# Where the dense products stand in a step of a fused scan and projection stage: three runs of three instead of three, one, two and three

## The chip, the cores and the metric

The kernel runs on one core of a Trainium2 chip. The time is the device time of one execution in microseconds (us). Five engines work side by side, each through its own list of instructions: TensorE (PE, with its weight loads shown apart as PEld), VectorE (DVE), ScalarE (ACT), GpSimd (POOL) and SyncE (SP, which issues most transfers). They meet through semaphores.

## The reference

One encoder layer over two request batches (1024 and 512 tokens, 1536 in all, 1024 channels, all in float32): a norm, a combined input projection, an RWKV-7 mixer (8 heads of 64, both directions) beside an HGRN2 mixer (4 heads of 128, both directions), an output projection, and a mixture of 32 experts. The part that matters here is the RWKV-7 recurrence and the HGRN2 columns of the input projection:

```python
def step(S, inp):                      # RWKV-7, one token
    r_t, w_t, k_t, v_t, kk_t, b_t = inp
    sa = jnp.einsum('dbhvk,dbhk->dbhv', S, -kk_t)
    S = S * w_t[..., None, :] + sa[..., None] * b_t[..., None, :] + v_t[..., None] * k_t[..., None, :]
    y_t = jnp.einsum('dbhvk,dbhk->dbhv', S, r_t)
    return S, y_t
...
u = jnp.einsum('btd,dc->btc', h, w_in[i])
y_b = _hgrn2_mixer(u, lb_all[:, i], hgrn_gnorm_w[i])
```

## The kernel before, in words

The stage concerned is `mix_rwkv_project_hgrn`. It does two things at once. The RWKV recurrence is cut into 48 chunks of 32 tokens, which must follow each other, because each chunk starts from the state that the last one left. Each chunk takes many small matmuls (tiles of 32x32, 64x64 or 64x32) with work of ACT and DVE between them. Between these small matmuls the same PE list holds the HGRN part of the input projection: 54 units (18 column blocks by 3 spans of 512 tokens), each 8 dense matmuls of 128x128 by 512 columns that add up in one PSUM bank (`pp`, two banks in turn, `project`, L1130). A profile shows each float32 matmul as two records, so 432 dense products are 864 records.

The order is written out by hand. A loop runs over 50 steps; step `it` works on three chunks at once: `a = it` (front: scores and the first powers of a triangular matrix), `b = it - 1` (the other powers), and `c = it - 2` (back: the state). The 2 first steps have no `c`, the 2 last no `a`. On PE a step is, in words of the code:

- `right(c)` (L1173, L1178), then 3 dense products, then power `I2` of `b` (L1160, into `m_ps_b`)
- `solve(c)` (L1187, L1190); its last matmul marks `UO`. ACT waits for `UO` and copies the result `u` from PSUM into `vz`, in four instructions (L1306), the last of which marks `u`
- `scores(a)` (L1150), then **1 dense product**
- `grow(c)` (L1199, L1203): it first waits for `u`, since it multiplies by `vz`; its last matmul marks `MO`, for which DVE waits to make the new state (L1428, L1431)
- power `I3` of `b` (L1160), then **2 dense products**
- power `I0` of `a` (L1158), which waits for `P0` of DVE (L1436); `P0` comes after ACT's `m0` (L1316) and after the new state
- 3 dense products, then `I4` (L1163) and `I1` (L1160, into `m_ps_a`)

`sent(step, run)` numbers the products: 9 in each of the first 32 steps, 8 in the others, whose first run is one shorter (2, 1, 2, 3). `done_in(step, lo, hi)` lists the units whose last product lies between two such positions; ACT reads a finished unit out of its PSUM bank (`unit`, L1259 to L1272) at a place in its own list that follows that position. A bank is filled again two units later.

Of the kernel before, what the change touches and what calls it, by code (L numbers as in the profile page):

```python
# [120 lines left out]
class Kernel:  # L121
# [751 lines left out]
    def mix_rwkv_project_hgrn(self, spent):  # L873
# [14 lines left out]
        RATE = 9  # L888
        FULL = UNITS * KT - (RATE - 1) * (CHUNKS + 2)
        with ExitStack() as ctx:  # L890
# [75 lines left out]
            def place(k, s, turned=False):  # L966

                first = SPANS * sum(2 if q == 1 else 1 for _, q in COLS[:k])
                return first + (2 * s + turned if COLS[k][1] == 1 else s)

            def sent(step, run):

                return RATE * step + run if step < FULL else RATE * FULL + (RATE - 1) * (step - FULL) + max(run - 1, 0)
# [5 lines left out]
            def done_in(step, lo, hi):  # L979

                out = []
                for n in range(UNITS):
                    k, s = divmod(n, SPANS)
                    for at, turned in ((KT * n + KT - 1, False), (KT * n + KT + 3, True)):
                        if sent(step, lo) <= at < sent(step, hi) and (not turned or COLS[k][1] == 1):
                            out.append((at, k, s, turned))
                return [o[1:] for o in sorted(out)]

            def whole(m):

                return ends(COLS.index((m // 2, 2 + m % 2)) * SPANS + SPANS - 1)

            def steps():

                for c in range(-2, CHUNKS):
                    yield c, c < CHUNKS - 2, -1 <= c < CHUNKS - 1, c >= 0

            nc.clear_and_free_semaphores(spent)
            with nc.Block() as block:  # L999
# [115 lines left out]
                def _(eng):  # L1115
# [3 lines left out]
                    def project(it, lo, hi):  # L1119

                        for p in range(sent(it, lo), sent(it, hi)):
                            n, c = divmod(p, KT)
                            k, s = divmod(n, SPANS)
                            if n >= UNITS:
                                return
                            if c == 0:
                                ko, so = divmod(n - 2, SPANS)
                                self.waits(eng, (w_loaded[k % 3], (k // 3 + 1) * 16) if s == 0 else None,
                                           act_h.at("unit", place(ko, so, COLS[ko][1] == 1)) if n >= 2 else None)
                            last = nc.tensor.matmul(pp[n % 2][:], wcol[(k + 2) % 3][:, c], self.hT[:, c, span(s)], start=c == 0,  # L1130
                                                    stop=c == KT - 1)
                            if c == KT - 1:
                                last.then_inc(*pe_h.inc("unit"))
                            ki, si = divmod(n - 1, SPANS)
                            if c == 3 and COLS[ki][1] == 1:
                                self.waits(eng, act_h.at("unit", place(ki, si)))
                                for i in range(SPAN // P):
                                    last = nc.tensor.transpose(pp[1 - n % 2][:, i * P:(i + 1) * P],
                                                               iraw[si][:, i * P:(i + 1) * P], self.ident[:])
                                last.then_inc(*pe_h.inc("unit"))  # L1140
# [66 lines left out]
                    for c, has_a, has_b, has_c in steps():  # L1207
                        it, a, b = c + 2, c + 2, c + 1
                        if has_c:
                            right(c)  # L1210
                        project(it, 0, 3)
                        if has_b:
                            self.waits(eng, dve_a.at("turn2", b))
                            power(ps_b, b % 2, 2).then_inc(*pe_b.inc("I2"))
                        if has_c:
                            solve(c)
                        if has_a:
                            scores(a)
                        project(it, 3, 4)
                        if has_c:  # L1220
                            grow(c)
                        if has_b:
                            self.waits(eng, dve_b.at("turn3", b))
                            power(ps_b, b % 2, 3).then_inc(*pe_b.inc("I3"))
                        project(it, 4, 6)
                        if has_a:
                            self.waits(eng, dve_a.at("P0", a))
                            power(ps_a, a % 2, 0).then_inc(*pe_a.inc("I0"))
                        project(it, 6, 9)
                        if has_b:  # L1230
                            self.waits(eng, dve_b.at("turn4", b))
                            power(ps_b, b % 2, 4).then_inc(*pe_b.inc("I4"))
                        if has_a:
                            self.waits(eng, dve_a.at("turn1", a))
                            power(ps_a, a % 2, 1).then_inc(*pe_a.inc("I1"))

                @block.scalar
                def _(eng):
# [10 lines left out]
                    def rows(a, w):  # L1249
                        nc.scalar.activation(kbt[a % RING][:, w::2], ps_s[:, w, :, 2 * CH:], ACT.Copy  # L1250
                                             ).then_inc(*act_a.inc(f"T{w}"))
# [41 lines left out]
                    for c, has_a, has_b, has_c in steps():  # L1293
                        it, a = c + 2, c + 2
                        if has_c:
                            self.waits(eng, pe_c.at("R", c))
                            nc.scalar.activation(rs[:].rearrange("p (i w) v -> p w i v", w=2), ps_ru, ACT.Copy
                                                 ).then_inc(*act_c.inc("r"))
                        for k, s, turned in done_in(it, 0, 3):
                            unit(k, s, turned)  # L1300
                        if has_c:
                            self.waits(eng, pe_c.at("UO", c))
                            for q in range(P // CH):
                                d = q % 2
                                out = vz[c % 2][quad[q], d * PAIRS:(d + 1) * PAIRS].rearrange("p (i w) v -> p w i v", w=2)
                                last = nc.scalar.activation(out, ps_ru[quad[q]], ACT.Copy)  # L1306
                            last.then_inc(*act_c.inc("u"))
                        if has_a:
                            self.waits(eng, pe_s.at("S", a))
                            rows(a, 1)  # L1310
                            self.waits(eng, dve_a.at("mask0", a))
                            rows(a, 0)
                            self.waits(eng, dve_a.at("mask1", a))
                            for q in range(P // CH):
                                d = q % 2
                                last = nc.scalar.activation(m0[quad[q]], sm[a % RING][quad[q], d * PAIRS:(d + 1) * PAIRS, 0:CH],  # L1316
                                                            ACT.Copy)
                            last.then_inc(*act_a.inc("m0"))
                        for k, s, turned in done_in(it, 3, 4):
                            unit(k, s, turned)  # L1320
                        for m in range(2 * PAIRS):
                            if it == whole(m) + 1:
                                logs(m)
                            if it == whole(m) + 3:
                                exps(m, 0)
                                exps(m, 1)
                            if it == whole(m) + 4:
                                exps(m, 2)
                                decays(m)
                        if has_c:  # L1330
                            self.waits(eng, dve_c.at("grown", c), (out_stored, 16 * 2 * (c // 4 - 1)) if c >= 8 else None)
                            nc.scalar.activation(by_way(oacc[c // 4 % 2])[:, :, :, c % 4 * CH:(c % 4 + 1) * CH], ps_o,
                                                 ACT.Copy).then_inc(*act_c.inc("O"))
                        for k, s, turned in done_in(it, 4, RATE):
                            unit(k, s, turned)

                @block.vector
# [1409 lines left out]
```

## Time and profile before

| | us |
|---|---|
| median of 3 runs | 2459.87 |
| lowest and highest | 2453.34, 2466.22 |
| profiled execution | 2454.77 |
| its span | 2453.0 |
| PE busy, share of the span | 2298.1, 94% |
| DVE, ACT, POOL busy | 1029.8, 704.9, 401.1 |
| dense products of the stage (L1130): first start, busy | 489.3, 428.4 |

The span is what lies between the first and the last recorded instruction. "Busy" of PE joins overlapping records, and the ends of matmuls are modelled, so the starts are what one should read. The fused stage runs from about 482 to 1250 us.

### The profile page before, as it was taken

How to read it: one execution, taken by the hardware profiler on the slowest of the kernel's cores; microseconds unless marked ns; L12 is line 12 of the kernel's file. 1: busy time of each engine (PE TensorE's matmuls, PEld its weight loads, DVE VectorE, ACT ScalarE, POOL GpSimd, SP SyncE). 2: the span in 40 equal slices, each digit the busy share in tenths (PEclk: the TensorE clock that was granted, in tenths of full speed). 3: DMA queues.
4: the chain of work that ended last, by engine and by line, in shares of the span. 5: the costliest groups of instructions: out<-in, count | busy, mean ns of one | idle time of the engine just before them, and what ended most of it. 6: DMA issues, size and time to landing. Idle time of an engine off the chain costs nothing. (4 is left out here: it accounts for less than half of the span.)

```text
span 2453.0 us, 64850 instructions
## 1 busy us (share of the span) xinstructions
PE 2298.1 (94%) x28182; PEld 1520.8 (62%) x28182; DVE 1029.8 (42%) x2157; ACT 704.9 (29%) x1398; POOL 401.1 (16%) x504
## 2 busy tenths in 40 slices
PE   7989999899999999999968899997799999999997
PEld 4444444356556666556647756664688888888883
DVE  3236767633554644645647534444111111111115
ACT  4134545433544453534512112221000000000003
POOL 0012222200000000000011000002543433333331
PEclk9999999999999999999988899998899999999999
DMA  4113434533343343432358333242899999999996
GB/s 136 34 48 121 135 133 144 185 68 87 88 107 89 90 114 72 115 98 65 105 186 287 112 108 112 78 157 76 309 326 356 335 356 332 359 352 340 363 315 223
DMA packets 351772, 436.49 MB, mean 178 GB/s; under 512 B 164512, under 2 KB 283440, under 8 KB 343344
## 3 DMA queue, kind: packets, MB, share of 16 engines
q1 hardware_dynamic: 335168, 397.94, 47.6%
q0 software_dynamic: 14256, 35.04, 5.6%
q8 instruction: 191, 3.13, 0.5%
q10 hardware_dynamic: 2112, 0.01, 0.1%
q14 instruction: 45, 0.37, 0.0%
HBM read 329.87 MB, written 102.93 MB: 176 GB/s over the span
## 5 line engine op out<-in xcount | busy, mean ns | idle before, releaser
L1130 PE MATMUL m_ps_pp<-hT,r_wcol 128*128 128x512 f32 x864 | 428.4, 621 | 9.0 <-PEq L348 9.0
L489 PE MATMUL r_pp<-hT,r_wcol 128*128 128x512 f32 x720 | 314.2, 596 | 9.3 <-DMA r_wcol<-in_w_in_dram 8.0
L2602 PE MATMUL e_ps_gu<-e_xT,e_wg 128*128 128x128 f32 x2048 | 236.8, 277 | 18.3 <-DVE e_xT L2677 18.3
L489 PEld LDWEIGHTS r_pp<-hT,r_wcol 128*128 128x128 f32 x720 | 136.2, 191 | 177.6 <-issue 166.1
L2602 PEld LDWEIGHTS e_ps_gu<-e_xT,e_wg 128*128 128x128 f32 x2048 | 234.1, 194 | 18.8 <-DVE e_xT L2677 18.8
L2602 PEld LDWEIGHTS e_ps_gu<-e_xT,e_wu 128*128 128x128 f32 x2048 | 233.6, 192 | 14.8 <-issue 14.8
L1130 PEld LDWEIGHTS m_ps_pp<-hT,r_wcol 128*128 128x128 f32 x864 | 148.7, 191 | 140.0 <-issue 129.1
L2602 PE MATMUL e_ps_gu<-e_xT,e_wu 128*128 128x128 f32 x2048 | 233.8, 275 | 0.0
L2611 PE MATMUL e_ps_y<-e_wd,e_hid 128*128 128x512 f32 x512 | 225.1, 592 | 1.1 <-DVE e_hid L2691 1.1
L2055 PE MATMUL o_ps_out<-o_wout,y 128*128 128x512 f32 x384 | 178.6, 610 | 5.0 <-DVE y L2261 5.0
L2684 DVE TENSOR_SCALAR e_y<-e_ps_y,e_row 128x512 f32<-128x512 f32 x32 | 24.0, 751 | 337.8 <-PE e_ps_y L2611 305.0
L2611 PEld LDWEIGHTS e_ps_y<-e_wd,e_hid 128*128 128x128 f32 x512 | 94.8, 190 | 108.5 <-issue 108.5
L2447 POOL DMA_INDIRECT e_x<-h,e_idx x140 | 136.5, 975 | 60.9 <-issue 32.1
L2650 ACT ACTIVATE e_silu<-e_ps_gu 128x512 f32<-128x512 f32 x32 | 19.1, 597 | 424.9 <-PE e_ps_gu L2602 410.8
L1838 POOL MEMSET g_mask<- 128x256 f32 x1 | 0.3, 311 | 758.0 <-POOLq L999 758.0
L1306 ACT ACTIVATE m_v<-m_ps_x 32x256 f32<-32x256 f32 x192 | 72.0, 375 | 168.7 <-PE m_ps_x L1190 167.0
L2055 PEld LDWEIGHTS o_ps_out<-o_wout,y 128*128 128x128 f32 x384 | 71.8, 197 | 78.6 <-issue 78.6
L2691 DVE TENSOR_TENSOR e_hid<-e_ps_gu,e_silu 128x512 f32<-128x512 f32 x32 | 22.1, 692 | 213.0 <-PE e_ps_gu L2602 213.0
L728 POOL TENSOR_TENSOR r_spans<-r_spans 128x512 f32<-128x512 f32 x24 | 41.8, 1761 | 385.8 <-DVE r_spans L818 385.8
L1616 POOL DMA_INDIRECT slots<-q_token,dest x24 | 24.9, 1039 | 349.8 <-issue 175.2
L2646 ACT ACTIVATE e_y<-e_ps_y,e_row 128x512 f32<-128x512 f32 x32 | 22.0, 687 | 204.7 <-PE e_ps_y L2611 186.2
L2677 DVE STREAM_TRANSPOSE e_xT<-e_x 128x1024 f32<-128x1024 f32 x33 | 67.2, 2035 | 21.6 <-DMA e_x<-h,e_idx 21.0
(354 smaller groups left out, 3348.9 us busy)
## 6 DMA issues: line engine op xcount, KB each, us to landing
e_wg<-in_moe_w_gate_dram SPq DMA_DIRECT2D x32, 2048.0 KB
e_wu<-in_moe_w_up_dram SPq DMA_DIRECT2D x32, 2048.0 KB, 14.6
e_wd<-in_moe_w_down_dram SPq DMA_DIRECT2D x32, 2048.0 KB
r_wcol<-in_w_in_dram SPq DMA_DIRECT2D x35, 512.0 KB, 5.6
ar<-r_ar SPq DMA_DIRECT2D x24, 512.0 KB, 2.7
kb<-r_kb SPq DMA_DIRECT2D x24, 512.0 KB, 2.7
m_ar<-ar SPq DMA_DIRECT2D x48, 256.0 KB, 4.9
m_kb<-kb SPq DMA_DIRECT2D x48, 256.0 KB, 3.9
```

The lines of the kernel that those rows point to most:

```text
L489: last = nc.tensor.matmul(pp[k % SPANS][:], wcol[q][:, c], self.hT[:, c, s * SPAN:(s + 1) * SPAN], start=c == 0, stop=c == KT - 1)
L728: nc.gpsimd.tensor_tensor(gx[d][:], gi[d][:], sg[d][:], ALU.subtract).then_inc(*pool_aux.inc(f"gx{d}"))
L1130: last = nc.tensor.matmul(pp[n % 2][:], wcol[(k + 2) % 3][:, c], self.hT[:, c, span(s)], start=c == 0, stop=c == KT - 1)
L1306: last = nc.scalar.activation(out, ps_ru[quad[q]], ACT.Copy)
L1616: self.nc.gpsimd.indirect_dma_start(self.slots, bass.IndirectOffsetOnAxis(ap=self.dest[k][:, t:t + 1], axis=0), self.token[k][:, t], None) ...
L2055: last = nc.tensor.matmul(ps_out[:, h * SPAN:(h + 1) * SPAN], y[:, k, tile(FINISHED[n])], wout[:, k, h * SPAN:(h + 1) * SPAN], start=k == ...
L2447: self.nc.gpsimd.indirect_dma_start(self.e_x[u][:, g], None, self.h2.rearrange("t (q e) -> (t q) e", q=4), bass.IndirectOffsetOnAxis(ap=se ...
L2602: last = nc.tensor.matmul(ps[:, q * P:(q + 1) * P], w[u][:, c, q * P:(q + 1) * P], xT[u][:, c * P:(c + 1) * P], start=c == 0, stop=c == KT ...
L2611: last = nc.tensor.matmul(ps_y[:, n * 512:(n + 1) * 512], hid[u][:, q * P:(q + 1) * P], wd[u][:, q, n * 512:(n + 1) * 512], start=q == 0, ...
L2677: nc.vector.transpose(xT[u][:].rearrange("p (c g j) -> p g c j", g=4, j=CH), x[u][:].rearrange("p g (i c) -> p g c i", c=KT)).then_inc(*dv ...
L2684: return nc.vector.tensor_scalar(y[u][:, 512:], ps_y[:, 512:], gate[u], None, ALU.mult)
L2691: made = nc.vector.tensor_tensor(hid[u][:], ps_u, silu[:], ALU.mult)
```

## The change

The single dense product between `scores` and `grow` moves behind `I3`, where it joins the two that stand there. The runs of a step are then 3, 3, 3 (in the later steps 2, 3, 3) instead of 3, 1, 2, 3. On ACT, the reading of a unit that ends with that product moves to the place where the units of the later products are read.

```diff
                         if has_a:
                             scores(a)
-                        project(it, 3, 4)
                         if has_c:
                             grow(c)
                         if has_b:
                             self.waits(eng, dve_b.at("turn3", b))
                             power(ps_b, b % 2, 3).then_inc(*pe_b.inc("I3"))
-                        project(it, 4, 6)
+                        project(it, 3, 6)
                         if has_a:
                             self.waits(eng, dve_a.at("P0", a))
...
                             last.then_inc(*act_a.inc("m0"))
-                        for k, s, turned in done_in(it, 3, 4):
-                            unit(k, s, turned)
                         for m in range(2 * PAIRS):
...
                                                  ACT.Copy).then_inc(*act_c.inc("O"))
-                        for k, s, turned in done_in(it, 4, RATE):
+                        for k, s, turned in done_in(it, 3, RATE):
                             unit(k, s, turned)
```

On PE, the middle of a step (chunk `c` = 12), from `solve` (L1187) to the last run of dense products; there a row's "x16" counts matmuls. Before:

```order
L1187 MATMUL m_ps_x<-m_rs,m_xt 32x64 x16
L1190 MATMUL m_ps_x<-m_ar,m_state 64x32 x16
L1150 MATMUL m_ps_s<-m_ar,m_kb 64x128 x16
L1130 MATMUL m_ps_pp<-hT,r_wcol 128x512
L1199 MATMUL m_ps_x<-m_v,m_kbt 64x64 x16
L1203 MATMUL m_ps_x<-m_sm,m_v 64x32 x16
L1160 MATMUL m_ps_b<-m_px,m_pw 32x64 x16
L1130 MATMUL m_ps_pp<-hT,r_wcol 128x512 x2
L1158 MATMUL m_ps_a<-m_m,m_pw 32x32 x16
```

and now:

```order
L1187 MATMUL m_ps_x<-m_rs,m_xt 32x64 x16
L1190 MATMUL m_ps_x<-m_ar,m_state 64x32 x16
L1150 MATMUL m_ps_s<-m_ar,m_kb 64x128 x16
L1199 MATMUL m_ps_x<-m_v,m_kbt 64x64 x16
L1203 MATMUL m_ps_x<-m_sm,m_v 64x32 x16
L1160 MATMUL m_ps_b<-m_px,m_pw 32x64 x16
L1130 MATMUL m_ps_pp<-hT,r_wcol 128x512 x3
L1158 MATMUL m_ps_a<-m_m,m_pw 32x32 x16
```

The product between L1150 and L1199 is gone, and L1199 follows the scores directly; the run behind `I3` has three.

On PE, the last step of the stage, which has no scores. Before:

```order
L1187 MATMUL m_ps_x<-m_rs,m_xt 32x64 x16
L1190 MATMUL m_ps_x<-m_ar,m_state 64x32 x16
L1130 MATMUL m_ps_pp<-hT,r_wcol 128x512
L1199 MATMUL m_ps_x<-m_v,m_kbt 64x64 x16
L1203 MATMUL m_ps_x<-m_sm,m_v 64x32 x16
L1130 MATMUL m_ps_pp<-hT,r_wcol 128x512 x5
```

and now:

```order
L1187 MATMUL m_ps_x<-m_rs,m_xt 32x64 x16
L1190 MATMUL m_ps_x<-m_ar,m_state 64x32 x16
L1199 MATMUL m_ps_x<-m_v,m_kbt 64x64 x16
L1203 MATMUL m_ps_x<-m_sm,m_v 64x32 x16
L1130 MATMUL m_ps_pp<-hT,r_wcol 128x512 x6
```

Here `grow` follows `solve` with nothing between them, and all six products of the step's rest stand behind it.

On ACT, one of the five steps in which a unit ends with the moved product (chunk `c` = 14, the turned copy L1262). Before:

```order
L1250 ACTIVATE m_kbt<-m_ps_s 128x4x64 x2
L1316 ACTIVATE m_m<-m_sm 32x128 x4
L1262 ACTIVATE h_vst<-m_ps_pp 128x512
L1332 ACTIVATE m_oacc<-m_ps_x 128x2x4x32
L1272 ACT_TABLE_LOAD
```

and now (three lines are gone from the file, so these lines have numbers lower by one, or by three below the second edit):

```order
L1249 ACTIVATE m_kbt<-m_ps_s 128x4x64 x2
L1315 ACTIVATE m_m<-m_sm 32x128 x4
L1329 ACTIVATE m_oacc<-m_ps_x 128x2x4x32
L1261 ACTIVATE h_vst<-m_ps_pp 128x512
L1271 ACT_TABLE_LOAD
```

The unit's copy now stands behind the copy of the chunk's output (`m_oacc`), which waits for DVE's first half of the new state.

## Rows read from the trace of the kernel before

**Rows 1.** The page's parts 1 and 2: busy times, slices, granted clock.
```profile
PE 2298.1 (94%) x28182; PEld 1520.8 (62%) x28182; DVE 1029.8 (42%) x2157; ACT 704.9 (29%) x1398; POOL 401.1 (16%) x504
...
PE   7989999899999999999968899997799999999997
...
PEclk9999999999999999999988899998899999999999
```

**Rows 2.** Busy time by stretch, the 46 full steps of the fused stage.
```profile
520.00:1228.00 708.00, 700.17 (x18570) 425.26 (x18574) 365.74 (x1031) 322.53 (x735) 0.00 (x0) 1.00 0.36 92
```

**Rows 3.** PE in order of time, chunk 19's step: start, length in us, line, records.
```profile
814.24 2.84 PE L1130 MATMUL m_ps_pp<-hT,r_wcol 128*128 128x512 f32 x6
817.02 0.65 PE L1160 MATMUL m_ps_b<-m_px,m_pw 32*32 32x64 f32 x32
...
818.94 0.23 PE L1190 MATMUL m_ps_x<-m_ar,m_state 64*64 64x32 f32 x2
819.00 1.07 PE L1150 MATMUL m_ps_s<-m_ar,m_kb 64*64 64x128 f32 x30
820.00 1.12 PE L1130 MATMUL m_ps_pp<-hT,r_wcol 128*128 128x512 f32 x2
821.05 0.69 PE L1199 MATMUL m_ps_x<-m_v,m_kbt 64*64 64x64 f32 x32
...
822.12 0.65 PE L1160 MATMUL m_ps_b<-m_px,m_pw 32*32 32x64 f32 x32
822.70 1.98 PE L1130 MATMUL m_ps_pp<-hT,r_wcol 128*128 128x512 f32 x4
824.61 0.45 PE L1158 MATMUL m_ps_a<-m_m,m_pw 32*32 32x32 f32 x32
824.99 2.84 PE L1130 MATMUL m_ps_pp<-hT,r_wcol 128*128 128x512 f32 x6
```

**Rows 4.** ACT and DVE in order of time, same step.
```profile
819.21 1.53 ACT L1306 ACTIVATE m_v<-m_ps_x 32x256 f32<-32x256 f32 x4 [1.49 <-PE m_ps_x L1190]
...
821.65 1.26 ACT L1316 ACTIVATE m_m<-m_sm 32x128 f32<-32x128 f32 x4 [0.22 <-DVE m_sm L1358]
...
822.98 0.69 DVE L1431 TENSOR_TENSOR m_state<-m_grown,m_decay 128x512 f32<-128x512 f32 x1
823.59 0.30 DVE L1436 STREAM_TRANSPOSE m_pw<-m_m 128x128 f32<-128x128 f32 x1
```

**Rows 5.** Waits from 489 to 1250 us: engine, line, released by, us, times, longest.
```profile
PEld m_ps_x L1199 <- ACT m_v L1306: 36.9, 47, 1.4
PEld m_ps_b L1163 <- issue: 35.8, 48, 0.8
...
PE m_ps_x L1199 <- ACT m_v L1306: 1.2, 2, 0.6
PE m_ps_x L1199 <- issue: 1.1, 2, 0.8
```

**Rows 6.** PE and ACT in order of time, chunk 46's step, without scores.
```profile
1229.71 1.12 PE L1130 MATMUL m_ps_pp<-hT,r_wcol 128*128 128x512 f32 x2
1231.41 0.69 PE L1199 MATMUL m_ps_x<-m_v,m_kbt 64*64 64x64 f32 x32 [0.58 <-ACT m_v L1306]
...
1229.83 1.54 ACT L1306 ACTIVATE m_v<-m_ps_x 32x256 f32<-32x256 f32 x4 [3.53 <-PE m_ps_x L1190]
```

**Rows 7.** Line L1306 alone: duration in ns, least, median, most.
```profile
L1306 ACT ACTIVATE m_v<-m_ps_x x192: 373/375/377, 525.3 to 1243.7; 32x256 f32<-32x256 f32 x192
```

**Rows 8.** Busy time by stretch: length, PE, PEld, DVE, ACT, POOL; clock; DMA share, GB/s.
```profile
1200.00:1400.00 200.00, 163.40 (x2329) 128.47 (x2326) 113.45 (x228) 55.21 (x112) 20.71 (x37) 0.86 0.60 190
...
1302.00:1305.20 3.20, 0.65 (x6) 0.56 (x6) 3.20 (x3) 0.00 (x0) 1.26 (x1) 1.00 0.97 326
1305.30:1315.50 10.20, 9.27 (x95) 7.88 (x96) 7.54 (x17) 2.82 (x6) 1.44 (x1) 0.50 0.75 264
1352.00:1376.00 24.00, 21.57 (x308) 20.68 (x307) 17.12 (x30) 4.78 (x9) 0.00 (x0) 1.00 0.50 154
```

## The prediction

> **What bounds the kernel now.** I read the page's busy times and slices first. PE is busy 94% of the span, and in the slices of the fused stage it stands at 9 throughout, at a full granted clock [rows 1]. The busy times by stretch say it more sharply: over the 46 full steps from 520 to 1228 us PE is busy 700.17 of 708 us, clock 1.00 [rows 2]. So in this stage whatever lengthens the PE list lengthens the kernel, and at most 7.8 us of idle time could swallow anything. The question is only what the moved product does to the PE list, which I read from the list itself, in order of time [rows 3].
>
> There the starts are what to read. A run of three dense products takes 814.24 to 817.02, that is 2.78 us. The single one takes 820.00 to 821.05, 1.05 us, and the run of two takes 822.70 to 824.61, 1.91 us. So a product costs 0.86 us, and each run 0.19 us on top (a changeover, where the small tiles must wait for the wide pipeline to empty). One run fewer promises 1.05 + 1.91 - 2.78 = 0.18 us, and this is the visible gain of the change.
>
> The second thing to see is what the single product hides. `grow` (L1199) needs ACT's four copies of `u`. They start at 819.21, right behind the last matmul of `solve` (818.94), and last 1.53 us, so they end at 820.74 [rows 4]. The scores are over at 820.00, where the single product starts, and `grow` starts at 821.05 [rows 3]. The copies are ready 0.31 us before `grow` starts, and 0.74 us after the scores have ended. The single product stands exactly in that hole.
>
> A caution on the list of waits: it charges 36.9 us in 47 waits of L1199's weight loads to ACT [rows 5]. Nearly all of it is no wait for ACT. After a dense run every first small weight load shows the same 0.76 us (L1163, which waits for nobody, has 35.8 us in 48 waits [rows 5]). Of the matmuls themselves only two waited for ACT, 1.2 us in all: they are the two last steps [rows 5, 6].
>
> **The change, part by part.**
>
> *`grow` loses its cover, in 46 steps.* The copies of `u` do not move: they wait for `solve`, which stands where it stood, and each copy takes 373 to 377 ns in all 192 cases, whatever PE does beside it [rows 7]. How soon `grow` starts behind them is shown by the last steps, where PE already waits: the copies end at 1229.83 + 1.54 = 1231.37, `grow` starts at 1231.41, 0.04 us later [rows 6]. So in the full step `grow` will start at 820.78 instead of 821.05, 0.27 us earlier, after a PE idle of about 0.7 us.
>
> *The run behind `I3` grows from two to three products*, from 1.91 to 2.78 us: 0.86 us more by the 0.86 per product. Together a step becomes 0.86 - 0.27 = 0.59 us longer. The same said the other way: the saved changeover is worth 0.19 us, the new hole costs 0.78 us (820.00 to 820.78). Over 46 steps this is 27.1 us.
>
> *Two steps lose less.* In two steps PE started `grow` late for reasons of its own ("issue", 1.1 us in all [rows 5]); there that delay would fall into the new wait: -1.1 us.
>
> *The two last steps* have no scores. There `grow` already waits for ACT and will start at the same moment, behind a longer idle; the product that filled part of the wait comes on top afterwards: 2 x 0.86 = 1.7 us.
>
> *The two first steps* have no `grow`. In the first the two runs already stand together; in the second only `I3` stands between them: -0.19 us once.
>
> *What is late next.* `MO` comes 0.27 us earlier, so DVE's new state is earlier too. `I0` waits for `P0`, which ends at 823.59 + 0.30 = 823.89 [rows 4], now before `I0` at 824.61 [rows 3]; `I0` moves to 825.20, so its cover only grows. `I4` and `I1` stand behind a run of three as before. The next `right` needs the state, finished at 823.67, more than 4 us ahead. Nothing turns late. Transfers are issued at fixed places and gain time in a longer step.
>
> *ACT's moved reads.* Only five units end with the moved product. Their copy goes behind the output copy. Their bank is filled again eight products later, or four behind a turned copy, at least 4 x 0.86 = 3.4 us of PE time, plus small tiles; none falls into a step with the extra exponentials or logarithms. I cost it at nothing; if that cover were gone it would be some tenths of a us, five times.
>
> *Sum:* 27.1 - 1.1 + 1.7 - 0.2 = +27.5 us on the profiled execution's 2454.77, that is 2482.3, a ratio of 1.0112. The median of the runs shown is 2459.87, 5.1 us above that execution; by the ratio it becomes 2487.4. I forecast **2487**.
>
> *Bounds.* The start of `grow` behind a longer idle is not shown in a full step. At worst it gains nothing over today's 821.05: 48 x 0.86 - 0.2 = +41.1 us, 2501. At best the longer steps also swallow all 7.8 us of PE's idle time of rows 2: 27.5 - 7.8 = +19.7, 2479.6. I take the value between, since the 0.04 us of rows 6 is the same wait on the same instruction. The runs of before scatter by 6 us to either side, which I add at the low end: 2474 to 2501.
>
> **The rivals.**
>
> *The wait does not appear, so that the merged run is a gain.* The change of a step is the new hole minus 0.19 us, so it decides at a hole of 0.19 us: the copies of `u` would have to end 0.59 us sooner than they do. For it: today they run beside a dense product that writes PSUM, and without it they might be quicker. Against it: most of their 1.53 us lies beside the scores in the full steps and beside the dense product in the last ones, and they take 1.53 and 1.54 us [rows 4, 6, 7]. If the hole vanished: 46 x -0.19 = -8.7 us, and in the two last steps 0.86 - 1.70 = -0.84 us each, together -10.4 us: 2449. Chance 0.07, with partial cases.
>
> *The clock falls.* The step would have 3.0 us from `I2` to the scores' end, the idle, and 1.65 us of `grow` and `I3`, without a dense product. In this trace the clock fell behind a stretch in which PE was busy 0.65 of 3.2 us, and was then at 1.2 GHz (0.50) for 10.2 us [rows 8]. If the stage came to the 0.86 of the stretch from 1200 to 1400 us, its 740 us would become 740 / 0.86 = 860, so 120 us on top of 27.5: 2607. Against it: from 1352 to 1376 PE idled 2.4 of 24 us, in small pieces and with no dense run of this stage's kind, and the clock stayed at 2.4 GHz (1.00) [rows 8]; the new idle is 0.74 of 15.8 us. Chance 0.05. The Trainium skill, "TensorE: Matmul & The Clock Gate", section "A second HAM failure mode: psum-queue depth-cycling", states the rule behind this rival: frequent short idles of PE between groups of matmuls can make the clock swing between its levels. By that rule the 2607 would hold; the row from 1352 to 1376 speaks against it here.
>
> *The forecast*, a hole of about 0.74 us in each step: chance 0.88.
>
> **How the numbers follow.** A measurement of this kernel tells some 0.5% from no change, 12.3 us. The forecast with its bounds (+19.7 to +41.1) and the clock lie above that: 0.88 + 0.05 = 0.93, of which I give 0.02 to "same" for scatter, so slower 0.91. The rival without a wait gives -10.4 us at full size, -0.4%, so it is mostly "same": 0.05, and 0.02 faster. Same is 0.07. The range 2474 to 2501 leaves out both rivals and some scatter, under 2 in 10.
>
> **What would show it.** In the profile after: L1199's matmuls wait for L1306 48 times instead of 2, 0.7 us each in a full step and 1.6 us in the last two, 37 us in all; PE's busy time hardly changes, and PE's idle in the stage grows by some 35 us; the scores are followed by `grow` 0.04 us behind the end of L1306; the runs of L1130 read 2.78 us three times; the distance from one `solve` to the next is 15.8 us where it is now 15.2; the clock stays at 1.00; the stages behind keep their length. Wrong would be: copies of `u` that end before the scores (then a small gain), a granted clock below 1.00 between 520 and 1260 us, or a wait of `I0` or `right` that is not there now.

## The result, and the profile after

The changed kernel takes 2497.82 us (median of 4 runs, 2491.99 to 2502.30) against 2458.47 us before: a ratio of 1.0159, 95% interval 1.0137 to 1.0181, or +34 to +45 us. It is slower, inside the forecast range (2474 to 2501), but 11 us above the forecast of 2487. The wait that the forecast named is there, to a hundredth of a microsecond in an undisturbed step; a second loss that it did not name comes on top.

The profiled execution has a span of 2500.5 us (2453.0 before). PE's busy time on the page is nearly unchanged (2298.1 us in [rows 1]), as a loss by waiting would have it:

```profile
PE 2306.3 (92%) x28182; PEld 1534.8 (61%) x28182; DVE 1028.2 (41%) x2157; ACT 705.5 (28%) x1398; POOL 401.2 (16%) x504
```

PE in order of time, chunk 18's step, which answers to [rows 3]:

```profile
820.97 0.23 PE L1190 MATMUL m_ps_x<-m_ar,m_state 64*64 64x32 f32 x2
821.03 1.07 PE L1150 MATMUL m_ps_s<-m_ar,m_kb 64*64 64x128 f32 x30
822.83 0.69 PE L1199 MATMUL m_ps_x<-m_v,m_kbt 64*64 64x64 f32 x32 [0.73 <-ACT m_v L1305]
823.34 0.62 PE L1203 MATMUL m_ps_x<-m_sm,m_v 64*64 64x32 f32 x32
823.89 0.65 PE L1160 MATMUL m_ps_b<-m_px,m_pw 32*32 32x64 f32 x32
824.47 2.84 PE L1130 MATMUL m_ps_pp<-hT,r_wcol 128*128 128x512 f32 x6
827.25 0.45 PE L1158 MATMUL m_ps_a<-m_m,m_pw 32*32 32x32 f32 x32
827.63 2.84 PE L1130 MATMUL m_ps_pp<-hT,r_wcol 128*128 128x512 f32 x6
```

and ACT beside it, which answers to [rows 4]:

```profile
821.25 1.53 ACT L1305 ACTIVATE m_v<-m_ps_x 32x256 f32<-32x256 f32 x4 [4.38 <-PE m_ps_x L1190]
```

The copies of `u` end at 821.25 + 1.53 = 822.78 and `grow` (L1199) starts at 822.83, 0.05 us later, after an idle of 0.73 us. The run behind `I3` has six records, three products, 2.78 us to the next start.

The waits of PE's matmuls from 500 to 1250 us, all rows (engine, line, released by, us, times, longest); they answer to [rows 5]:

```profile
PE m_ps_x L1199 <- ACT m_v L1305: 31.7, 45, 0.7
PE m_ps_b L1160 <- issue: 4.7, 6, 2.1
PE m_ps_x L1199 <- issue: 2.7, 3, 1.8
PE m_ps_x L1190 <- issue: 1.8, 3, 0.9
PE m_ps_x L1187 <- issue: 1.8, 3, 0.8
PE m_ps_x L1203 <- issue: 1.5, 2, 0.9
```

The first row is the new wait. The five others, where PE waits for nothing that the profile names, sum to 12.5 us; in the same stretch of the kernel before such rows sum to 7.2 us (L1199's 1.1 us of them stands in [rows 5]), of which 1.60 us are no such stop: there `right` waits for ACT's output copy, which ends at 999.31, and starts at 999.41. That these rows have grown is the first sign of the second loss.

(The rows of the order quoted for chunk 12 leave out four transposes, L1138, that stand in front of L1158 in that step in both kernels. They change nothing in the comparison.)

To see where the 39 us sit, I measured in each trace the distance from one chunk's `right` (first start of L1173) to the next one's, and took the difference to the kernel before, chunk by chunk, over 47 steps. (One execution of each is compared. They took 2454.77 and 2502.30 us, 47.5 us apart where the medians are 39 us apart, so the sums come out higher too.)

| kernel | median of a step | sum of 47 steps | PE idle on "issue", 500 to 1250 us | stage time at clock 0.50 |
|---|---|---|---|---|
| before | 0 | 0 | 7.2 | 0 |
| changed | +0.62 | +43.8 | 12.5 | 23.9 |

In the steps that nothing disturbs the difference is +0.60 us, 15.80 us where it was 15.20; the forecast had 0.59. But the sum lies 14.7 us above 47 times the median, and 17 steps that are more than 0.25 us off the median make up 14.0 us of that. The largest are chunk 33's, +4.88 us, chunk 46's, +3.91 us, and chunk 12's, +3.50 us. In chunk 12 the kernel before shows, on PE in order of time:

```profile
713.20 0.63 PE L1160 MATMUL m_ps_b<-m_px,m_pw 32*32 32x64 f32 x26
714.63 0.31 PE L1160 MATMUL m_ps_b<-m_px,m_pw 32*32 32x64 f32 x6 [0.80 <-issue]
```

and the changed kernel:

```profile
721.97 0.64 PE L1160 MATMUL m_ps_b<-m_px,m_pw 32*32 32x64 f32 x28
724.67 0.42 PE L1160 MATMUL m_ps_b<-m_px,m_pw 32*32 32x64 f32 x4 [2.07 <-issue]
```

PE stops in the middle of a group of small matmuls that wait for nobody. It stops behind the 26th record before and behind the 28th now, and the moved product has just two records: the stop hangs on a place in the instruction list, not on data. In the changed kernel the traffic by queue in this stop (722 to 724.7 us) shows one transfer of instructions:

```profile
q8 instruction: 1, 0.02, 2.2%
```

In the records of that queue it is a block of 16 KB that starts at 722.26, 0.34 us before PE falls idle, and takes 0.95 us. A stop at a fixed place of the list, with nothing to wait for and a block of instructions on its way, reads as PE having run out of loaded instructions. The Trainium skill, "Runtime: NRT & Kernel Launch", section "Instruction fetch mechanics", says that instructions come in blocks of 16 KiB and that crossing a block's end is mostly hidden; the size agrees with the trace, and most blocks are hidden here too, but this one costs 0.80 us before the change and 2.07 us after it.

The other stops bear this reading out. From 500 to 1250 us all 17 rows of "issue" in the changed kernel end 1.2 to 1.6 us after a 16 KB block of this queue has landed, and so do 10 of the 11 in the kernel before, 1.2 to 1.5 us after (the eleventh is the wait of `right` named above). The blocks come only every 5 us, so chance would give about one in ten. From 520 to 1270 us there are also 147 of them, one for every 255 of PE's matmuls, weight loads and queue instructions together.

Behind such a stop the clock fell. Busy time by stretch (length, PE, PEld, DVE, ACT, POOL; then the granted clock):

```profile
520.00:1270.00 750.00, 704.16 (x18634) 435.21 (x18610) 366.38 (x1032) 323.53 (x737) 0.00 (x0) 0.99 0.34 87
724.70:728.10 3.40, 3.40 (x8) 1.66 (x8) 0.80 (x3) 1.17 (x4) 0.00 (x0) 0.50 0.11 24
1066.00:1072.80 6.80, 6.18 (x86) 3.88 (x86) 2.49 (x7) 3.37 (x7) 0.00 (x0) 0.50 0.07 16
```

The first row answers to [rows 2], where the clock was 1.00 and PE idled 7.8 us; now PE idles 45.8 us. The two others are low stretches (1.2 GHz), one right behind the stop in chunk 12 and one that begins 0.6 us before the end of a stop of 1.85 us in chunk 33, the step that is 4.88 us longer. Not every such stop is followed by a fall: the kernel before idles for 1.30 us on "issue" at 1094 us, and its clock is 1.00 from 504 to 1254 us.

### The profile page after: what moved, and what is told of

The parts are those of the page before. It is cut to its first block and busy times, and to the rows that moved or that the text cites. A ratio compares the mean times of both kernels' runs of the same rounds, so it can differ in the third digit from the quotient of the medians.

```text
span 2500.5 us, 64850 instructions
## 1 busy us (share of the span) xinstructions
PE 2306.3 (92%) x28182; PEld 1534.8 (61%) x28182; DVE 1028.2 (41%) x2157; ACT 705.5 (28%) x1398; POOL 401.2 (16%) x504
## 5 line engine op out<-in xcount | busy, mean ns | idle before, releaser
L1130 PE MATMUL m_ps_pp<-hT,r_wcol 128*128 128x512 f32 x864 | 421.4, 622 | 9.0 <-PEq L348 9.0
L1130 PEld LDWEIGHTS m_ps_pp<-hT,r_wcol 128*128 128x128 f32 x864 | 155.4, 194 | 158.4 <-issue 147.8
L1355 DVE TENSOR_TENSOR m_sm<-m_ps_s,m_mask 128x256 f32<-128x256 f32 x96 | 40.0, 423 | 88.6 <-PE m_ps_s L1150 66.3
```

The lines of the kernel that those rows point to most:

```text
L1355: nc.vector.tensor_tensor(by_dir(sm[a % RING][:, w::2]), by_dir(ps_s[:, w, :, 0:2 * CH]), mask[:].unsqueeze(2).broadcast_to((P, 2, 2, 2 * ...
```

## The experiments

Theory A is the forecast's: the moved product had covered ACT's copies of `u`. The rivals are named in each expectation.

**TensorE's edit alone, and ScalarE's edit alone.**

```diff
                         if has_a:
                             scores(a)
-                        project(it, 3, 4)
...
-                        project(it, 4, 6)
+                        project(it, 3, 6)
```

> Only TensorE's list is changed (the single product moves behind I3); ScalarE reads the units where it did before. Theory A, the hole: grow loses the work that covered ScalarE's four copies of u, so each step has a wait of 0.73 us in front of L1199, and the result is that of the whole change: +34 to +45 us on before (ratio 1.0137 to 1.0181). Rival R, ScalarE's moved reads (five units) are part of the loss: then this kernel is nearer to before than the whole change is, below +30 us.

Measured: ratio 1.0182 (1.0158 to 1.0206), that is +39 to +51 us. The step's median is +0.62 us as in the whole change. Rival R asked for a result nearer to before; it is the other way, if anything.

```diff
-                        for k, s, turned in done_in(it, 3, 4):
-                            unit(k, s, turned)
...
-                        for k, s, turned in done_in(it, 4, RATE):
+                        for k, s, turned in done_in(it, 3, RATE):
                             unit(k, s, turned)
```

> Only ScalarE's list is changed: the five units that end with the single product are read behind the output copy; TensorE's list is that of before. Theory A: no change, within 5 us of before; L1199's matmuls wait for ScalarE only in the two last steps. Rival R: the moved reads cost 5 us or more.

Measured: 0.9993 (0.9976 to 1.0009), step median 0.00 us. The five moved reads cost nothing. The loss is all in the PE list.

**The moved product joins the last run.** An edit of the changed kernel.

```diff
-                        project(it, 3, 6)
+                        project(it, 3, 5)
...
-                        project(it, 6, 9)
+                        project(it, 5, 9)
```

> The moved product stands in the last run: runs of three, two and four, and still none between the scores and grow. Theory A: the hole is the same (0.73 us in a full step), the number of runs is the same as in the changed kernel, so +34 to +45 us on before, the same as the changed kernel within 5 us. Rival, it matters that the run behind I3 grew (I0 or what follows I0 turns late): then this kernel is clearly nearer to before.

Measured: 1.0140 (1.0115 to 1.0165), +28 to +41 us; step median +0.60 us. Where the product goes makes no difference that these runs can tell; that it left its place does.

**A filler in the hole.** An edit of the changed kernel.

```diff
+                        n, k = divmod(sent(it, 3), KT)
+                        if has_c and k and n < UNITS:
+                            nc.tensor.matmul(pp[n % 2][:, 0:256], zero[:], self.hT[:, 0, 0:256], start=False, stop=False,
+                                             skip_group_check=True)
                         if has_c:
                             grow(c)
```

(`zero` is a new tile of 128x128, cleared once by POOL at the start of the stage.)

> The changed kernel with one more matmul of 256 columns, with zero weights, added to the current dense bank between the scores and grow, in 44 of the 48 steps; it changes no value. It takes 0.43 us and a changeover of 0.19 us, 0.62 us in all, less than the hole of 0.73 us. Theory A alone: the hole is set by ScalarE, grow starts as before the filler, 0.05 us behind the copies, and the time is that of the changed kernel (+34 to +45 us). Theory A with B, the clock: in the changed kernel the granted clock fell four times in this stage (20.5 us at 0.50), which accounts for the part of the loss over +27.5 us; with less idle time it does not fall and the kernel comes out at +25 to +32 us.

Measured: 1.0127 (1.0093 to 1.0161), +23 to +40 us: the interval holds both answers, so the time does not settle it. The trace says more. 44 matmuls of 0.6 us have been added and an undisturbed step is +0.60 us, the same as without them: `grow` does start when ACT is done and not when PE is (in one step the copies end at 821.91 and `grow` starts at 821.96). The clock was low for 3.4 us of the stage instead of 23.9 us, and the sum over the steps is +32.6 us instead of +43.8 us, in one execution each.

**The copies of `u` split over ACT and DVE, in the changed kernel and in the one before.**

```diff
-                            for q in range(P // CH):
+                            for q in range(2):
...
+                        if has_c:
+                            self.waits(eng, pe_c.at("UO", c))
+                            for q in range(2, P // CH):
+                                d = q % 2
+                                out = vz[c % 2][quad[q], d * PAIRS:(d + 1) * PAIRS].rearrange("p (i w) v -> p w i v", w=2)
+                                last = nc.vector.tensor_copy(out, ps_ru[quad[q]])
+                            last.then_inc(*dve_u.inc("u"))
```

(`grow` waits for DVE's mark as well as for ACT's.)

> The changed kernel, but two of the four copies of u are made by VectorE beside ScalarE's other two, so u is ready after about 0.8 us instead of 1.53 us, some 0.05 us behind the scores' end. Theory A: the hole is gone in the 46 full steps; the merged run then gives what it promised, 0.14 to 0.19 us a step, and in the last two steps the wait shrinks from 1.6 to 0.9 us: -7 to -10 us on before. Rival, the loss is not the wait for u but the order of the products (clock, changeover from scores to grow): the time stays over +20 us.

> The kernel before with the same split of the copies of u. Theory A: the single product already covers the copies, so a faster u gains nothing in the 46 full steps and 0.6 us in each of the two last: 0 to -2 us. Rival, the copies bind in the kernel before too: -10 us or more.

Measured: the kernel before with the split is unchanged, 0.9998 (0.9982 to 1.0014). The changed kernel with the split is at 1.0098 (1.0080 to 1.0115), +20 to +28 us. Theory A's -7 to -10 us is refuted, the rival's +20 us or more was met, and this was the most useful miss. The waits of PE's matmuls in it, 500 to 1250 us:

```profile
PE m_ps_b L1161 <- issue: 8.9, 10, 2.7
PE m_ps_x L1200 <- issue: 8.6, 10, 2.5
...
PE m_ps_x L1204 <- issue: 3.5, 6, 1.6
PE m_ps_a L1159 <- DVE m_pw L1441: 2.5, 5, 0.6
PE m_ps_x L1188 <- issue: 1.6, 3, 0.7
PE m_ps_x L1191 <- issue: 1.3, 3, 0.5
```

The wait for ACT is gone, and a step in which PE does not stop is back at -0.02 us. (It does not gain the changeover, since DVE's two copies took 0.87 us and not the 0.8 I had assumed, and with that some wait is left.) But only 15 of 47 steps lie within 0.25 us of that; 32 are disturbed (and not some 15, as the expectation of the run with split and filler has it), and the median of all is +0.48 us. The waits on "issue" have nearly doubled, to 24.2 us with one row of 0.3 us more; 1.7 us of them, in two steps, end 0.10 us behind DVE's copies and are waits for these, and 29 of 33 stops in the stage follow the landing of a block as above. A second cost is in the row of L1159: in five steps `I0` waits for `P0`, 2.5 us in all. The stop of chunk 12 is there as well, in the same place:

```profile
723.54 0.64 PE L1161 MATMUL m_ps_b<-m_px,m_pw 32*32 32x64 f32 x28
726.86 0.30 PE L1161 MATMUL m_ps_b<-m_px,m_pw 32*32 32x64 f32 x4 [2.67 <-issue]
```

Between the first and the second dense run of a step there now stand 224 small matmul records (`I2`, `solve`, scores, `grow`, `I3`), with as many weight loads, and no dense product. I read this as a stretch that uses up instructions faster than they come; in the changed kernel without the split, the 0.73 us of waiting would then have given the supply part of the time it needs.

**The split and the filler together.** The two edits above, both in the changed kernel.

> The changed kernel with the copies of u split over ScalarE and VectorE (no wait in front of grow) and, in 44 of 48 steps, the zero-weight matmul of 256 columns between the scores and grow. The split alone left an undisturbed step as long as in the kernel before (-0.02 us) and still lost 24 us, in some 15 disturbed steps. Theory S, instruction supply: with no dense product among the 224 small matmul records from I2 to I3, TensorE runs out of loaded instructions, and that is where the 24 us went; the filler gives the supply time, so it costs its 0.62 us in each step (about +27 us) and takes most of the 24 us away: +25 to +35 us on before. Rival, the stalls have nothing to do with what stands between: 24 + 27, +45 us or more.

Measured: 1.0121 (1.0075 to 1.0166), median 2487.57 against 2456.26 us, +18 to +41 us. The range of theory S is met and that of its rival (+45 or more) is not reached: 44 fillers of 0.62 us are 27 us of added PE time, and yet the two ratios (1.0121 and 1.0098) are only some 6 us apart; the interval of this one is 23 us wide, so the size is uncertain. PE's idle on "issue" from 520 to 1228 us is down from 22.8 us with the split alone to 13.2 us, and the clock was low for 6.8 us of the stage instead of 13.6 us, in one execution each. The stop in chunk 12 has moved in the list as a place would:

```profile
716.81 0.31 PE L1163 MATMUL m_ps_b<-m_px,m_pw 32*32 32x64 f32 x6
718.43 0.60 PE L1163 MATMUL m_ps_b<-m_px,m_pw 32*32 32x64 f32 x26 [1.31 <-issue]
```

Eleven fillers stand ahead of it, 22 records, and it comes behind the 6th record instead of the 28th.

**Three products in front of `grow`, none behind `I3`.** DVE also makes `P0` and `X0` ahead of the new state.

```diff
-                        project(it, 3, 4)
+                        project(it, 3, 6)
                         if has_c:
                             grow(c)
...
-                        project(it, 4, 6)
...
-                        for k, s, turned in done_in(it, 3, 4):
+                        for k, s, turned in done_in(it, 3, 6):
...
-                        for k, s, turned in done_in(it, 4, RATE):
+                        for k, s, turned in done_in(it, 6, RATE):
```

> Three runs of three as well, but all three products of the middle stand between the scores and grow, none behind I3; VectorE makes P0 and X0 ahead of the new state, so that I0 need not wait for the state. Theory A: the copies are covered, one changeover is saved: 46 times 0.19 us, -9 us on before (2 us less if I0 waits here and there). Rival, runs of three lose in themselves: over +20 us.

Measured: 0.9932 (0.9915 to 0.9949), 2444.59 us, -13 to -21 us. This is also runs of three, and it beats both kernels. The step in its trace:

```profile
814.22 1.07 PE L1150 MATMUL m_ps_s<-m_ar,m_kb 64*64 64x128 f32 x30
815.22 2.84 PE L1130 MATMUL m_ps_pp<-hT,r_wcol 128*128 128x512 f32 x6
817.99 0.69 PE L1199 MATMUL m_ps_x<-m_v,m_kbt 64*64 64x64 f32 x32
...
819.05 0.65 PE L1160 MATMUL m_ps_b<-m_px,m_pw 32*32 32x64 f32 x32
819.53 0.47 PE L1158 MATMUL m_ps_a<-m_m,m_pw 32*32 32x32 f32 x32
```

A step is 0.29 us shorter, not the 0.19 us expected. `I3` to `I0` directly takes 0.48 us where `I3` to a dense run took 0.58 [rows 3]: a dense run costs 0.10 us at its start as well as 0.19 us at its end. That is 13.6 us over 47 steps. In its profiled execution the steps sum to only -10.0 us, with 9.0 us on "issue" and a clock that was low for 10.2 us of the stage. Against the 17 us of the medians that is partly the choice of executions: the two that are compared differ by 10.2 us (2444.53 and 2454.77), and the kernel before had a median of 2461.22 beside this run. The rest is not settled.

**The same without DVE's new order, and DVE's new order alone.**

> Runs of three with all three middle products in front of grow, but VectorE's order as before (P0 behind the new state). In the kernel with two products before grow, I0 started 2.90 us behind grow's start, held by P0; with P0 made early and three products it started 1.54 us behind it. So I0 should wait here, 1.36 us in each step: a step of 16.27 us instead of 15.20, +45 to +55 us on before. Rival, no wait: -17 us as with P0 early.

Measured: 1.0139 (1.0084 to 1.0195), +21 to +48 us by the interval, +34 by the medians, under the 45 to 55 expected. The mechanism is as expected, the step's median is +1.05 us where 1.07 was worked out:

```profile
825.83 0.69 PE L1199 MATMUL m_ps_x<-m_v,m_kbt 64*64 64x64 f32 x32
...
828.73 0.45 PE L1158 MATMUL m_ps_a<-m_m,m_pw 32*32 32x32 f32 x32 [1.18 <-DVE m_pw L1435]
```

`I0` starts 828.73 - 825.83 = 2.90 us behind `grow`, held by `P0`. What was wrong is that all else adds: the sum of the steps, +42.3 us, is 7.2 us below 47 medians. Only 4 stops in this stage follow the landing of a block, where the kernel before has 10, which fits that PE's waiting also gives the instructions time. Another 7.7 us of its profiled execution were gained outside these 47 steps, for no reason that I know.

> The kernel before with VectorE making P0 and X0 ahead of the new state, as in the kernel with three products before grow; TensorE's list is that of before. Theory A: I0 does not wait for P0 in the kernel before (P0 is ready 0.7 us ahead of it), so there is nothing to gain: within 5 us of before. Rival, the 0.7 per cent that the kernel with three products before grow gained comes from VectorE's order: -10 us or more.

Measured: 1.0010 (0.9991 to 1.0029), step median 0.00 us. DVE's order gains nothing by itself; it only permits the other one.

**Two products in front of `grow`.**

```diff
-                        project(it, 3, 4)
+                        project(it, 3, 5)
...
-                        project(it, 4, 6)
+                        project(it, 5, 6)
```

(ACT's reads follow, with 5 for 4.)

> Runs of three, two, one and three: one product more in front of grow, four runs as before. Theory A: the hole of 0.78 us is already filled by one product, a second one there covers nothing more: same as before within 5 us (2 to 3 us more if DVE's state or I0 turns late).

Measured: 0.9990 (0.9971 to 1.0008). No difference in the time, though the step's median is +0.20 us in the trace (the sum is +4.7 us). There the single product behind `I3` takes longer than the single product of [rows 3]:

```profile
826.81 1.13 PE L1130 MATMUL m_ps_pp<-hT,r_wcol 128*128 128x512 f32 x2
828.07 0.45 PE L1158 MATMUL m_ps_a<-m_m,m_pw 32*32 32x32 f32 x32
```

1.26 us to the next start instead of 1.05: `P0` ends at 828.01 and `I0` starts at 828.07, so `I0` waits 0.2 us for `P0`, hidden in the modelled end of the product.

**The changed kernel again.**

> The changed kernel once more, beside the three others. Theory A with the disturbed steps: +34 to +45 us again; 0.60 us in each undisturbed step, about 28 us in all, and the rest in a dozen steps, the same chunks as in the first execution (12 and 33 among them) if they hang on places in the list, others if they hang on chance.

Measured: 1.0149 (1.0087 to 1.0211), +21 to +52 us. The step's median is +0.62 us again, the sum +37.6 us, 8.4 us above 47 medians, with 14 disturbed steps. Chunk 12's is again +3.02 us (3.14 with TensorE's edit alone, 4.39 with the product in the last run), chunk 33's +1.44 us after 4.88. Counted in PE's records, 11 of the 14 stops that this execution has on "issue" (without one of `right`) come within one record of a stop of the first execution, in the same chunk. So most places stay, and how much each costs varies from one execution to the next. Chunk 46's step is +0.86 us here, as the forecast had it for the last steps; the +3.91 us of the first execution had 6.8 us of low clock in it. PE idled 10.0 us on "issue" (12.5 us in the first execution), and the clock was low for 10.2 us of the stage (23.9 us).

## Why the prediction was right, and where it was short

- *`grow` loses its cover, 0.59 us a step:* right. Measured 0.60 us, with `grow` 0.05 us behind the copies (0.04 was taken) and an idle of 0.73 us (0.74 was said). L1199 waits for ACT in all 48 steps, 45 of them in the 31.7 us shown up to 1250 us; over the whole stage it is 35.7 us (37 was said).
- *The copies of `u` do not move:* right, 1.53 us as before. The rival without a wait did not happen.
- *Nothing turns late, ACT's reads cost nothing:* right. The edit of ACT alone measured 0.9993.
- *A changeover is worth 0.19 us:* too small for the general case, 0.29 us by the kernel with three products in front of `grow`. In the change itself it did not count, as PE waits for ACT there.
- *The step that failed is "Two steps lose less", -1.1 us, and the bound that the longer steps might swallow PE's 7.8 us of idle.* The forecast took the two "issue" waits of L1199 for delays that the new wait would absorb. Both end 1.4 to 1.5 us after the landing of a block of instructions, like nearly all of PE's idle on "issue". That idle was not swallowed; it grew, from 7.2 us to 12.5 and 10.0 us, and the clock fell behind some of the longest stops. From 500 to 1290 us, 4 to 13 stops follow a landing in the seven kernels with a product in front of `grow` (10 in the kernel before), 15 to 29 in the five executions without one (17 and 15 in the changed kernel), 12 and 20 with the filler. So the moved product kept many of these stops away; that it did so by giving the supply time is the reading that fits, and is not shown.
- *The clock rival* was given 0.05 and 120 us. It came in a small form: five short low stretches in the first execution, 23.9 us, two in the second, 10.2 us. At half speed that can have cost at most 12 and 5 us. The Trainium skill's rule on frequent short idles ("TensorE: Matmul & The Clock Gate", section "A second HAM failure mode: psum-queue depth-cycling") holds here in part: the 0.73 us in every step did not make the clock swing. Of the five falls four stand at a single idle of 1.6 to 2.1 us (two of them in the last two steps, where PE waits 1.63 us for ACT), and one behind idles of 0.64 and 0.72 us close together.
- *That the time lies inside the range is in part luck.* The upper end, 2501, stood for a `grow` that gains nothing over its old start. It did gain: in the steps shown, `grow` starts 1.80 us behind the start of the scores' long row and no longer 2.05, a gain of 0.25 us where the forecast had 0.27; and what filled the room was a loss that had no term in the sum.

The sum then reads: 27.5 us forecast, and 16.3 us more in the steps of the first execution (43.8), of which 5.3 us are more idle on "issue" and the rest is no more than the low clock can have cost. In the second execution it is 10.1 us more, of which 2.8 us are idle and at most 5 us clock, so some 2 us are not accounted for. How the part over 27.5 us divides between instruction supply and clock was not isolated: the filler that was to do it changed both, and its interval is too wide.

## What to carry to other kernels

A short piece of independent work between a producer and its consumer is there for the time that it covers: before joining it to its like, look up on the other engine when the consumer's operand is ready, and compare that with the start of the work, not with the list of waits, which shows nothing while the cover stands. Runs of equal length are no aim in themselves: three runs of three cost 1.6% in one arrangement and gained 0.7% in the other, and what differed was which side of `grow` the products stood on, together with how early DVE made the operand of `I0`: with the products on the right side and that operand late, the cost was 1.4%. A dense product among small matmuls can also be worth more than the wait that it covers: without it, PE stopped more often behind blocks of its own instructions.

## What the runs showed of the hardware that had not been expected

- PE can stand still for up to 2.7 us with nothing to wait for that the profile names, and goes on 1.2 to 1.6 us after a 16 KB block of instructions has landed (all 17 stops of the changed kernel). In chunk 12 the place in the list is fixed: behind record 26 before, 28 with the product moved, 6 with 11 fillers of two records ahead of it.
- Taking away a wait (0.73 us a step) made more and longer stops: 12.5 us of idle on "issue" became 24.2 us (1.7 us of it waits for DVE), and the kernel gained only 15 of 39 us.
- A dense run between small matmuls costs 0.10 us at its start and 0.19 us at its end beyond its products of 0.86 us.
